# ScalarE rounds all mixer weight units at its visits to projections; GpSimd takes only the remainders of units 4 to 35

**Profile.** The page is one execution under the profiler, slowest core; times in us unless marked ns, Lnnn a source line. Parts: engine busy times, 40 slices in busy tenths (PEclk is TensorE's granted clock), DMA queues, the critical chain, the costliest instruction groups (busy, mean ns, idle before and its releaser), DMA issues.

```text
span 1704.0 us, 23141 instructions
## 1 busy us (share of the span) xinstructions
PE 1328.0 (78%) x8114; PEld 1158.6 (68%) x8114; DVE 1044.7 (61%) x1268; ACT 746.5 (44%) x804; POOL 323.9 (19%) x190
## 2 busy tenths in 40 slices
PE   7668989979419999999059589898783399999960
PEld 7667879769318777777059588787772387777750
DVE  3487260642538888887653953525425388888857
ACT  2231211210328888887423312121102488888853
POOL 1530152602120000000215313344111200000010
PEclk9885888969759999999569768798896699999995
DMA  7740131323068999998502201222220699999943
GB/s 192 239 136 2 52 112 53 99 61 116 1 223 323 386 375 396 389 393 290 188 19 82 63 25 32 83 87 65 78 99 18 246 374 392 394 397 392 393 162 120
DMA packets 169948, 321.50 MB, mean 189 GB/s; under 512 B 42968, under 2 KB 106128, under 8 KB 169744
## 3 DMA queue, kind: packets, MB, share of 16 engines
q1 hardware_dynamic: 126128, 248.37, 40.2%
q10 hardware_dynamic: 38624, 53.30, 9.0%
q0 software_dynamic: 5120, 18.81, 2.8%
HBM read 278.16 MB, written 42.31 MB: 188 GB/s over the span
## 4 chain that ended last, share of the span: by engine, by line
PE 46%; DVE 22%; issue 12%; ACT 8%; DVEq 4%; DMA 3%; ACTq 2%; SPq 2%; POOL 1%; POOLq 0%
PE ps L582 12%; PE ps L889 8%; PE ps L784 6%; DVE ws L1881 4%; PE ps L866 4%; PE ps L590 3%; ACT ws L1242 2%; DVE ws_more L1881 2%; PE ps L638 2%; PE ps L730 2%; SPq L383 1%; DVE x L1739 1%; DVE x L1737 1%; DMA xd<-x,di 1%; PE ps L848 1%
## 5 line engine op out<-in xcount | busy, mean ns | idle before, releaser
L582 PE MATMUL ps<-xsT,ws 128*128 128x260 f32 x2112 | 273.1, 294 | 23.8 <-ACTq L977 13.9
L582 PEld LDWEIGHTS ps<-xsT,ws 128*128 128x128 f32 x2112 | 270.4, 200 | 26.2 <-ACTq L977 14.1
L866 PE MATMUL ps<-ws,XeT 128*128 128x512 f32 x1152 | 276.3, 396 | 1.5 <-DVE XeT L1887 1.5
L866 PEld LDWEIGHTS ps<-ws,XeT 128*128 128x128 f32 x1152 | 215.4, 189 | 48.0 <-issue 2.3
L475 POOL TENSOR_TENSOR ws<-raw,ws 128x1024 fp32r<-128x1024 f32 x64 | 163.6, 2556 | 11.8 <-issue 2.9
L1881 DVE TENSOR_TENSOR ws<-raw,ws 128x1024 fp32r<-128x1024 f32 x128 | 152.0, 1220 | 19.0 <-ACT ws L1242 18.7
L473 POOL TENSOR_SCALAR ws<-raw 128x1024 fp32r<-128x1024 f32 x64 | 81.6, 1275 | 371.9 <-issue 346.4
L1242 ACT ACTIVATE ws<-raw 128x1024 fp32r<-128x1024 f32 x128 | 129.0, 1055 | 19.2 <-PE ps L889 15.6
L784 PE MATMUL ps<-ws,xsT 128*128 128x256 f32 (+1 forms) x960 | 121.0, 290 | 10.6 <-DVE xsT L1702 10.6
L784 PEld LDWEIGHTS ps<-ws,xsT 128*128 128x128 f32 (+1 forms) x960 | 114.6, 178 | 16.8 <-issue 11.1
L523 POOL DMA_INDIRECT yb<-yd,do x4 | 3.5, 872 | 641.7 <-DMA yd<-yb 641.1
(11 more groups left out here) (349 smaller groups left out, 2044.9 us busy)
## 6 DMA issues: line engine op xcount, KB each, us to landing
raw<-in_exp_w_up SPq DMA_DIRECT2D x96, 512.0 KB, 8.5
raw<-in_exp_w_gate SPq DMA_DIRECT2D x64, 512.0 KB, 8.4
raw<-in_w_in SPq DMA_DIRECT2D x56, 512.0 KB, 4.1
raw_b<-in_exp_w_gate SPq DMA_DIRECT2D x48, 512.0 KB, 8.7
raw_a<-in_exp_w_down SPq DMA_DIRECT2D x48, 512.0 KB, 5.1
raw_b<-in_exp_w_down SPq DMA_DIRECT2D x48, 512.0 KB, 7.6
raw_a<-in_exp_w_up SPq DMA_DIRECT2D x32, 512.0 KB, 8.5
raw<-in_exp_w_down SPq DMA_DIRECT2D x32, 512.0 KB, 8.6
```

The lines of the kernel that those rows point to most:

```text
L582: op = nc.tensor.matmul(ps[:, b + 2 * c + th, 0:HALF], w[a][:, k, c * P:(c + 1) * P], xsT[:, bb, 4 * half + k, th * HALF:(th + 1) * HALF], ...
L866: op = nc.tensor.matmul(ps[:, 2 * e + m, :], XeT[:, bb, e, 2 * q + kk, :], w[a][:, kk, :], start=q + kk + i3 == 0, stop=q == 3 and kk == 1 ...
```

**Starting point.**

- time, median of 3: 1702.54 us
- profiled execution: 1705.9 us, span 1704.0 us
- PE busy: 1328.0 us (78%)
- DVE busy: 1044.7 us (61%)
- ACT busy: 746.5 us (44%)
- POOL busy: 323.9 us (19%)
- L475 POOL (low), 64 times: 163.6 us, 2556 ns each
- L473 POOL (high), 64 times: 81.6 us, 1275 ns each
- chain that ended last: PE 46%, DVE 22%, issue 12%, ACT 8%, POOL 1%

**Reference program.**

```python
D_MODEL, SEQ, DEPTH, DEC_BATCH, D_IN = 1024, 512, 2, 8, 3584   # 520 tokens in all
for l in range(DEPTH):
    proj = jnp.einsum('btd,de->bte', x, w_in[l])
    xa, ga, qb, fb, vb, gb, qc, kc, vc, gc = jnp.split(proj, pts, axis=-1)
    ya, h_new, conv_new = _rglru_mixer(xa, ga, ...)      # gates, sqrt, scan over time
    yb, sb_new = _hgrn2_mixer(qb, fb, vb, gb, ...)
    yc, sc_new = _retention_mixer(qc, kc, vc, gc, ...)
    y_mix = jnp.einsum('bte,ed->btd', jnp.concatenate([ya, yb, yc], axis=-1), w_out[l])
    x = _layernorm(ALPHA * x + y_mix, ln1_g[l], ln1_b[l])
    x = _layernorm(ALPHA * x + _moe(x, ...), ln2_g[l], ln2_b[l])
```

**Change tried.** For units 4 to 35 ScalarE writes the high half and GpSimd keeps only the subtraction, started by a new semaphore `m_high`. At its visit number p (`part()`, counted from 1, from the second visit on), and before it waits for that visit's projection to be done, ScalarE rounds units 2p and 2p+1, those of the part that TensorE takes next. Units 30 and 31 are rounded after the last square root of the third mixer, units 32 to 35 after the last pieces of the mixers' output have been rounded.

```diff
             def mixer_parts(l, pairs, k):

                 slot = k % RAW_SLOTS
-                dst = [mixer_split(k, part) for part in range(2)]
-                pool.wait_ge(mixer_raw_loaded[slot], l * (MIX_UNITS // RAW_SLOTS * 16) + (k // RAW_SLOTS + 1) * 16)
-                wait_apart(pool, s["m_used"], l * MIX_UNITS + k - SPLIT_SLOTS + 1)
-                nc.gpsimd.tensor_scalar(dst[0], raw[:, slot, :], 1.0, 0.0, ALU.mult, ALU.add)
-                pool.drain()
-                nc.gpsimd.tensor_tensor(dst[1], raw[:, slot, :], dst[0].bitcast(f32), ALU.subtract).then_inc(s["m_low"], 1)
+                pool.wait_ge(s["m_high"], l * (MIX_UNITS - FIRST_UNITS) + k - FIRST_UNITS + 1)
+                nc.gpsimd.tensor_tensor(mixer_split(k, 1), raw[:, slot, :], mixer_split(k, 0).bitcast(f32), ALU.subtract)\
+                    .then_inc(s["m_low"], 1)
...
+                def mixer_highs(p):
+
+                    for k in (2 * p, 2 * p + 1):
+                        act.wait_ge(mixer_raw_loaded[k % RAW_SLOTS], l * (MIX_UNITS // RAW_SLOTS * 16) + (k // RAW_SLOTS + 1) * 16)
+                        act.wait_ge(s["m_used"], l * MIX_UNITS + k - SPLIT_SLOTS + 1)
+                        nc.scalar.activation(mixer_split(k, 0), raw[:, k % RAW_SLOTS, :], ACT.Identity).then_inc(s["m_high"], 1)
+
                 def part():

                     b = turn()
                     parts[0] += 1
+                    if parts[0] > 1:
+                        mixer_highs(parts[0])
                     act.wait_ge(s["m_used"], l * MIX_UNITS + 2 * parts[0])
                     return b, ps[:, b:b + 4, 0:HALF]
...
+                for p in range(len(IN_PARTS) + 1, len(IN_PARTS) + 2):
+                    mixer_highs(p)
                 for k in (KC - 2, KC - 1):
                     act.wait_ge(s["y_c"], 4 * l + k - KC + 5)
                     nc.scalar.activation(ysT[:, 0, k, :], y32[:, k, :], ACT.Copy).then_inc(s["y_high"], 1)
+                for p in range(len(IN_PARTS) + 2, MIX_UNITS // 2):
+                    mixer_highs(p)
                 turns[0] += 4
```

More of the change, by code:

```diff
@@ L285, in build_program @@
         SEMS = """waits_apart ident_loaded kept_sb tables_loaded params_loaded zeroed params_ready small_in small_exp prob_exp lg_shifted x_tile_ready
-          passes_known m_low m_used w_high v_split g_split e_used
+          passes_known m_high m_low m_used w_high v_split g_split e_used
           xT_ps xT_high xT_low
```

**Effect.** New time over old: 0.9955, so close to no change.

Over 20 runs each the changed kernel took 1692.59 us (1681.74 to 1704.05) and the kernel before 1702.84 us (1689.57 to 1706.42). The ratio is 0.9955, 95% interval 0.9935 to 0.9974: 7.7 us less by the ratio (4 to 11), 10.25 by the medians. The time lies in the forecast range, but it moved clear of noise where no change was forecast.

The account below looks back on a forecast made before the run. Prediction: TensorE's projections and short VectorE steps between them set the mixers' end. Gains of 18.5 us against costs of 19 us meant about no change, 1703 us, 8 times in 10 within 1691 to 1714.

Parts of the forecast that it names:

- At the start VectorE's parameter steps are hindered: Layer 0 start: parameters come 11 us sooner without GpSimd beside them, less 1.05 and 2.4 given back; 7.5 us gained once.
- Three hindered steps in the recurrence: Recurrence: three VectorE delays beside remainders cost about 6 us per layer; units 14 and 15 move behind them, gaining 4.
- Less contention in the third mixer: Third mixer: less contention with GpSimd, 1.5 us gained per layer.
- the way to slower: Roundings delay visits, remainders meet VectorE's last steps before the output projection, recurrence gains nothing: 1714 us; slower by over 0.5%: 0.22.
- gc0 starts 7.5 us late per layer: Second mixer's gc0: ScalarE rounds units 18 and 19 only after waiting for y_b; 7.5 us lost per layer.
- After this idle time the lower clock costs 2 us per layer more: At gc0 after TensorE's idle time: a part may take 14.3 us in place of 11.6, so 2 more per layer.
- the forecast cost: Sum of costs, 19 us: gc0's late start, 7.5 us per layer, and the lower clock after it, 2 more.
- two sums near 19 us: Whole kernel: gains of 18.5 us at the start, recurrence and third mixer, against costs of 19 us at gc0.

**Why the prediction of no change was wrong.**

The main cause of the measured 7.7 us: GpSimd's passes moved away from VectorE's short steps on the critical path, and this brought more than the late rounding of gc0's units took. Waits alone show that the order is worth this much. With three waits on GpSimd added to the kernel before, and both passes left there, the kernel took 1673.2 us instead of 1702.75; 19 to 23 us of that remain at like granted clocks. With gc0's two units rounded ahead of ScalarE's wait, the changed kernel took 1675.61 us, 22.3 below the kernel before by the ratio; as it stands it keeps 7.7 of that. GpSimd's shorter work has a part too: with its first pass put back into the changed kernel, beside ScalarE's rounding, the kernel took 1698.02 us, only 2.4 below the kernel before and not clear of noise.

- *At the start VectorE's parameter steps are hindered, 7.5 us gained once.* Right: fb began 8.6 us earlier (56.26 to 47.66), of which 1.1 was that the parameters had landed earlier in that execution. With this part alone done, by a wait in the kernel before, the kernel took 1694.82 us against 1701.45.
- *Three hindered steps in the recurrence, 4 us per layer.* Right in size, in part by luck: the lead grew by 3.4 us in layer 0 and 4.6 in layer 1. But only units 14 and 15 moved away; the remainders of 12 and 13 slid beside the scan (6.54 us for 3.13). Holding GpSimd there alone, by a wait in the kernel before, gave 10.4 us in all.
- *Less contention in the third mixer, 1.5 us per layer.* Too small: TensorE's waits ahead of its state matmuls fell from 5.4 to 3.2 us in layer 0 and from 5.5 to 3.1 in layer 1, 4.6 us together in place of 3.
- *No term for VectorE's steps ahead of the output projection; remainders there stood only in the sentence on the way to slower.* This was the failed step. The remainders of units 30 and 31 did meet VectorE there, and cost it 0.1 us, as the 3.4 us reciprocal runs undisturbed beside them. What counted was the remainder of unit 32. Before, it lay beside VectorE's last two steps (layer 0):

```profile
374.69 2.60 POOL L475 TENSOR_TENSOR ws<-raw,ws 128x1024 fp32r<-128x1024 f32 x1
375.01 3.44 DVE L1702 TENSOR_TENSOR xsT<-y,xsT 128x520 fp32r<-128x520 f32 x2
```

  In the changed kernel it comes behind them:

```profile
366.60 1.49 DVE L1712 TENSOR_TENSOR xsT<-y,xsT 128x520 fp32r<-128x520 f32 x2
```

  TensorE's waits of 5.3 us in each layer became 3.2 and 3.8. That is 3.6 us gained which the sum put at nothing. With three waits on GpSimd in the kernel before, one of them holding unit 32 back to this place, they became 3.2 and 3.3.
- *gc0 starts 7.5 us late per layer, since its units are rounded at a visit that waits for y_b.* Right: TensorE waited 7.3 and 7.1 us.
- *After this idle time the lower clock costs 2 us per layer more.* Right for gc0 itself: behind the wait it took 14.44 and 13.18 us, and 11.61 in both layers of the kernel before and of four variants in which TensorE did not wait there. What the clock did further behind differs from execution to execution, so whether 2 us per layer was too much stays open. Rounding gc0's units early gave back 14.6 us by the ratios and 14 to 18 at like clocks; the waits are 14.4 and the forecast cost was 19, and the interval, some 6 us either way, holds both.

Put together from the traces: gains of 8.6, 8.0, 4.6 and 3.6 us make 24.8, the last two of them read from TensorE's waits, where the forecast had 18.5. Of the 6.3 us between them 3.6 are the missing term, 1.6 the third mixer and 1.1 the earlier parameters. Less the forecast cost of 19 us that leaves 5.8, less the waits of 14.4 alone 10.4; measured were 7.7 by the ratio and 10.25 by the medians. So the forecast of no change took the balance of two sums near 19 us as sure, and an error of 6 us in one of them decided the sign. The row of the missing term stood in the trace of the kernel before: two VectorE steps of 0.7 us each that took 3.44 us beside a GpSimd pass, the same pattern as in the start and the recurrence, which were used.

The Trainium skill, SBUF — State Buffer, section "SBUF: two separate sides", says that VectorE and GpSimd share a pair of ports as an exclusive lock for a whole instruction, for VectorE when it runs in a two-port mode, or when it has two SBUF inputs and the GpSimd instruction reads SBUF. The traces agree, to about 0.15 us: in layer 1 of the kernel before the GpSimd pass from 948.71 ended at 951.36 and VectorE's two-input pass, issued at 949.03 and 1.24 us long alone, ended at 952.45, that is 1.09 us behind it. By that rule a step of 0.16 us can cost a whole remainder of 2.4, and the trace has one at 2.34.

**What to carry to other kernels.**

Ask not only how long a helper engine is busy but beside what: a short VectorE step of 0.16 us took nearly the whole of a GpSimd pass here (2.34 of 2.40 us), so look through the critical chain for every VectorE row that is longer than its like elsewhere, and price them all. A wait that holds the helper back for some microseconds gave here more (19 to 23 us at like clocks) than handing half its work to a third engine (7.7). Where work is hung on another engine's in-order visits, check each visit for what it already waits for; a single one (for the second mixer's result, y_b) took back about 15 of 22 us here.

**What the runs showed of the hardware.**

- Contention with GpSimd went by the kind of VectorE step and not by its length: a step on 2 columns went from 0.16 us to 2.34, two scans from 2.34 us to 6.54 beside two remainders, but a reciprocal over 1040 columns took 6.65 us with a GpSimd pass beside it (before, at 934.40) as well as without (after, at 1044.53).
- Single executions of one kernel differ by the mean granted clock: the changed kernel's 20 runs go from 1704.05 us at 0.850 to 1681.74 at 0.860 and 1686.13 at 0.863. Differences of half a per cent need many runs, or places compared within the trace.
- After an idle time of 7 us TensorE's next work began at a lower granted clock: in layer 0 of the changed kernel it was 0.73 from 212 to 220 us, where TensorE idled, and in gc0 0.57 from 220 to 227 us, between the levels of 1.2 GHz (0.5) and 2.4 GHz (1.0), and 1.00 from 227 to 234; in the kernel before gc0 had 1.00 throughout. Behind the wait it ran 2.8 us longer and 1.6 in layer 1. The eight state matmuls behind it were shorter than in the kernel before (6.47 and 4.54 us for 7.19), but they were also without that idle time, when gc0's units were rounded early (6.74 and 5.33).
